# Two-block transformer kernel: five tail tiles in the feed-forwards, all downs two tiles back, norm transposes moved among the products

## What was changed

Five tiles instead of four are summed by token halves at the end of each feed-forward, with rings of five for the activations and the down weights (the fifth place of the weights lies over `gbo`). The lag between a tile's gate and up products and the down that follows them is two in all feed-forwards. The transposes of the first token half of the next stage move in front of the last tile's last down (after feed-forwards 0 to 3); those of the second half move into the middle of tile 1's token product. Some fills go. The first two weight splits of the stage behind feed-forwards 0 and 2 are made in the last two tiles, as in the others, and no longer inside the norm; in the norm, VectorE's split of the transposed first half comes before the sums of the second.

```diff
-TAIL = 4
-RING = 4
-DOWN_LAG = (2, 1)
+TAIL = 5
+RING = 5
+DOWN_LAG = (2, 2)
...
+        at_gbo = -(-nc.sbuf_base // 32) * 32
         gbo = sb("gbo", [P, M, D])
+        hi_dn = [over(f"hi_dn{i}", ...) for i in range(4)] + [over("hi_dn4", D, at_gbo)]
+        lo_dn = [over(f"lo_dn{i}", ...) for i in range(4)] + [over("lo_dn4", D, at_gbo + 4 * D)]
...
             def gate_up_tokens(...):
                     if turned is not None and k == KD // 2:
                         turn_products(turned)
+                    if norm_turned is not None and k == KD // 2:
+                        turn(x, norm_turned, 1)
...
-            def ffn(f, i, src):
+            def ffn(f, i, src, turned_next=None):
                 tail = range(FFN_TILES[f] - TAIL, FFN_TILES[f])
-                turn(src, i, 0)
                 idle = 6 + tile_no(f, 0) % 2
-                fill(idle, 4)
+                if f % 2:
+                    fill(idle, 2)
+                else:
+                    turn(src, i, 0)
+                    fill(idle, 4)
...
                     gate_up_tokens(f, 0, 0, i)
-                    gate_up_tokens(f, 1, 0)
+                    gate_up_tokens(f, 1, 0, norm_turned=i)
                     fill(idle, 1)
-                    turn(src, i, 1)
-                    fill(idle, 4)
                     gate_up_tokens(f, 0, 1, i)
                     gate_up_tokens(f, 1, 1, turned=tile_no(f, 0))
                     down(f, 0, 0)
                     turn_products(tile_no(f, 1))
                     down(f, 0, 1)
                 lag = DOWN_LAG[f > 0]
                 for j in range(BY_TOKENS if f else 0, FFN_TILES[f]):
                     gate_up(f, j, i if j == 0 else None)
                     if lag <= j < tail[0] + lag:
                         for m in range(M):
                             down(f, j - lag, m)
                 for m in range(M):
                     for j in tail:
+                        if m == 1 and j == tail[-1] and turned_next is not None:
+                            turn(x, turned_next, 0)
                         down(f, j, m)
...
             def first_projections(l):
-                turn(x, i, 0)
-                fill(7, 4)
+                fill(7, 2)
                 token_half(c, 0, bank[0][:, 0:WCOLS], i)
...
 # ScalarE, norm: the split of the next stage's tile 1 goes
-                    if m == 0 and i in (2, 5):
-                        weights_high(CHUNK_NO["ffn", i // 2 + i % 2, 1])
 # ScalarE and VectorE, ffn: the last two tiles split what follows, in all feed-forwards
-                    if follows and j < tiles - (2 if f in (0, 2) else 1):
+                    if follows and j < tiles - 1:
                         weights_high(CHUNK_NO["ffn", f, j] + 2)      # VectorE: weights_low
...
 # VectorE, norm
                 for m in range(M):
-                    if m == 0 and i in (2, 5):
-                        weights_low(CHUNK_NO["ffn", i // 2 + i % 2, 0])
+                    if m == 1 and i != LAST:
+                        turned_low(i, 0)
                     for h in range(2):
                         add(i, m, h)
                     centre(i, m)
-                    if m == 1 and i != LAST:
-                        turned_low(i, 0)
-                        if i in (2, 5):
-                            weights_low(CHUNK_NO["ffn", i // 2 + i % 2, 1])
                     normalize(i, m)
```

More of the change, by code:

```diff
@@ L270, in program @@
         hi_out2, lo_out2 = over("hi_out2", KD * WCOLS, at_proj), over("lo_out2", KD * WCOLS, at_proj + 4 * KD * WCOLS)
-        hi_dn = [over(f"hi_dn{i}", D, (at_down, at_proj)[i // 2] + 4 * D * (i % 2)) for i in range(RING)]
-        lo_dn = [over(f"lo_dn{i}", D, (at_down, at_proj)[i // 2] + 4 * (KD * WCOLS + D * (i % 2))) for i in range(RING)]
         act32 = sb("act32", [P, 2, S])
@@ L290, in program @@
         rs = sb("rs", [P, M])
+        at_gbo = -(-nc.sbuf_base // 32) * 32
         gbo = sb("gbo", [P, M, D])
+        hi_dn = [over(f"hi_dn{i}", D, (at_down, at_proj)[i // 2] + 4 * D * (i % 2)) for i in range(4)] + [over("hi_dn4", D, at_gbo)]
+        lo_dn = [over(f"lo_dn{i}", D, (at_down, at_proj)[i // 2] + 4 * (KD * WCOLS + D * (i % 2))) for i in range(4)] + [over("lo_dn4", D, at_gbo + 4 * D)]
         ones = sb("ones", [P, 1])
@@ L899, in turn_products, with gate_up_tokens @@
                 i.then_inc(act_turned.sem, act_turned.one(g))
-            def gate_up_tokens(f, j, m, event=None, turned=None):
+            def gate_up_tokens(f, j, m, event=None, turned=None, norm_turned=None):
                 g, c = tile_no(f, j), CHUNK_NO["ffn", f, j]
@@ L1110, in tensor_program @@
                     out_part(m, h, 1)
-            ffn(0, 1, n)
+            ffn(0, 1, n, 2)
             def first_projections(l):
@@ L1357, in tensor_program @@
             for l in range(LAYERS):
-                ffn(1 + 2 * l, 2 + 3 * l, x)
+                ffn(1 + 2 * l, 2 + 3 * l, x, 3 + 3 * l)
                 mixers(l)
-                ffn(2 + 2 * l, 4 + 3 * l, x)
+                ffn(2 + 2 * l, 4 + 3 * l, x, 5 + 3 * l if l + 1 < LAYERS else None)
         def scalar_program(act):
@@ L1502, in ffn @@
                     if follows and j == tiles - 1:
-                        weights_high(CHUNK_NO["ffn", f, j] + (1 if f in (0, 2) else 2))
+                        weights_high(CHUNK_NO["ffn", f, j] + 2)
                     for jd in downs_after(f, j):
@@ L1963, in ffn @@
                         prod_low.sem, prod_low.one(g))
-                    if follows and j == tiles - 1 and f not in (0, 2):
+                    if follows and j == tiles - 1:
                         weights_low(CHUNK_NO["ffn", f, j] + 2)
```

## The program it belongs to

```python
# first block, feed-forward 0 (D_FF = 2688: 21 tiles of 128)
h = rmsnorm(x, norm_ffn)
gate = causal_dwconv(h @ ffn_w_gate, ffn_conv_w, ffn_conv_b)
x = x + (gelu(gate) * (h @ ffn_w_val)) @ ffn_w_down
# second block, per layer: feed-forwards 1, 2 and 3, 4 (D_FF = 2816: 22 tiles)
x = layer_norm(alpha * x + 0.5 * swiglu(x, w_gu[l, 0], w_down[l, 0]))
x = layer_norm(alpha * x + token_mixers(x))
x = layer_norm(alpha * x + 0.5 * swiglu(x, w_gu[l, 1], w_down[l, 1]))
```

## The kernel as it stood

| what | value |
|---|---|
| time, median of 3 runs | 1371.44 us (1369.67 to 1371.88) |
| profiled execution: its own time | 1369.14 us |
| profiled execution: span in the trace | 1367.7 us |
| TensorE products (PE) busy | 1332.6 us, 97% of the span |
| VectorE (DVE) busy | 893.4 us, 65% |
| ScalarE (ACT) busy | 754.5 us, 55% |
| chain that ended last: share of PE, DVE, ACT | 77%, 11%, 8% |
| mean granted TensorE clock | 0.997 of full speed |

### One profiled run, no edit

How to read it: one execution, slowest core, us unless ns; L and a number is a source line. 1 busy time by engine, 2 the same in 40 slices (tenths; PEclk the granted TensorE clock), 3 DMA queues, 4 the chain that set the end, 5 groups by cost and what they waited for, 6 DMA issues and landing times.

```text
span 1367.7 us, 20216 instructions
## 1 busy us (share of the span) xinstructions
PE 1332.6 (97%) x8047; PEld 1152.7 (84%) x8047; DVE 893.4 (65%) x1329; ACT 754.5 (55%) x1216; POOL 80.4 (6%) x132
## 2 busy tenths in 40 slices
PE   7999999999999999999999999999999999999997
PEld 6888788887888889888888888888889887888886
DVE  5887776776665567465766657666667465765565
ACT  6776555555555554655555555655554655555553
POOL 2121000000000002400000000000001500000000
PEclk9999999999999999999999999999999999999999
DMA  7334576664866654233576665766655333476660
GB/s 236 124 124 150 153 223 207 195 204 123 246 186 191 195 155 143 93 124 95 158 243 187 185 189 151 225 198 192 186 159 147 104 124 93 129 233 198 195 196 34
DMA packets 294958, 228.90 MB, mean 167 GB/s; under 512 B 13247, under 2 KB 271442, under 8 KB 294866
## 3 DMA queue, kind: packets, MB, share of 16 engines
q1 hardware_dynamic: 294850, 227.62, 54.9%
q10 hardware_dynamic: 16, 0.00, 0.0%
HBM read 226.54 MB, written 1.05 MB: 166 GB/s over the span
## 4 chain that ended last, share of the span: by engine, by line
PE 77%; DVE 11%; ACT 8%; issue 2%; DMA 2%; POOL 0%; SPq 0%; DVEq 0%; ACTq 0%
PE bank L887 21%; PE bank L804 12%; PE bank L805 12%; PE bank L806 12%; PE bank L890 11%; DVE lo_gu L1766 4%; ACT hi_gu L1372 3%; PE bank L1275 3%; DVE lo_dn L1771 2%; PE bank L1244 2%; DVE conv L1950 1%; PE bank L1255 1%; DMA st_dn<-in_ffn_w_down 1%; ACT conv L1488 1%; DVE xT L1781 1%
## 5 line engine op out<-in xcount | busy, mean ns | idle before, releaser
L887 PE MATMUL bank<-xT,hi_gu 128*128 128x512 f32 x1616 | 404.7, 392 | 4.9 <-DVE lo_gu L1766 4.7
L1766 DVE TENSOR_TENSOR lo_gu<-st_gu,hi_gu 128x2048 fp32r<-128x2048 f32 (+1 forms) x145 | 322.6, 2228 | 100.6 <-ACT hi_gu L1372 100.6
L887 PEld LDWEIGHTS bank<-xT,hi_gu 128*128 128x128 f32 x1616 | 295.4, 189 | 65.7 <-DVE lo_gu L1766 7.9
L1372 ACT ACTIVATE hi_gu<-st_gu 128x2048 fp32r<-128x2048 f32 (+2 forms) x146 | 269.8, 1853 | 0.4 <-DMA st_gu<-in_w_in 0.3
L890 PEld LDWEIGHTS bank<-xT,lo_gu 128*128 128x128 f32 x1616 | 221.1, 191 | 15.9
L890 PE MATMUL bank<-xT,lo_gu 128*128 128x256 f32 x1616 | 225.8, 283 | 0.0
L804 PE MATMUL bank<-hi_dn,actTh 128*128 128x512 f32 x436 | 171.5, 393 | 0.0
L805 PE MATMUL bank<-lo_dn,actTh 128*128 128x512 f32 x436 | 170.8, 392 | 0.0
L806 PE MATMUL bank<-hi_dn,actTl 128*128 128x512 f32 x436 | 169.7, 389 | 0.0
L1953 DVE TENSOR_TENSOR act<-act,bank 128x256 f32<-128x256 f32 x101 | 42.5, 421 | 172.8 <-ACT act L1495 172.8
L1379 ACT ACTIVATE hi_dn<-st_dn 128x1024 fp32r<-128x1024 f32 x109 | 114.1, 1056 | 68.3 <-DMA st_dn<-in_ffn_w_down 68.3
(11 more groups left out here) (294 smaller groups left out, 1821.5 us busy)
## 6 DMA issues: line engine op xcount, KB each, us to landing
st_gu<-in_ffn_w_gu SPq DMA_DIRECT2D x176, 512.0 KB, 5.2
st_dn<-in_ffn_w_down SPq DMA_DIRECT2D x109, 512.0 KB, 6.4
st_gu<-in_w_in SPq DMA_DIRECT2D x23, 1024.0 KB, 5.3
st_gu<-in_w_out SPq DMA_DIRECT2D x24, 512.0 KB, 4.2
st_gu<-in_ffn_w_gate SPq DMA_DIRECT2D x21, 512.0 KB, 4.2
st_gu<-in_ffn_w_val SPq DMA_DIRECT2D x21, 512.0 KB, 5.6
st_gu<-in_w_in SPq DMA_DIRECT2D x10, 512.0 KB, 4.1
gb<-in_ln_g SPq DMA_DIRECT2D x6, 512.0 KB, 7.0
```

Of the source, the lines that this page charges most:

```text
L887: pe.matmul(b[:, :], hv[:, w, k, :], xT[:, k, :, :].rearrange("p a b -> p (a b)"), start=k == 0, stop=k == KD - 1, skip_group_check=True)
L1372: i = act.activation(high, staged, ACT.Copy)
L1766: i = dve.tensor_tensor(low, staged, high.bitcast(F32), ALU.subtract)
```

## Measured

The kernel now needs 0.77% more time.

| what | before | after |
|---|---|---|
| time, median | 1370.77 us (4 runs) | 1381.18 us (4 runs, 1380.07 to 1382.01) |
| ratio | | 1.0077, 95% interval 1.0064 to 1.0089: 8.8 to 12.2 us slower |
| profiled execution: time, span | 1369.14 us, 1367.7 us | 1380.45 us, 1379.0 us |
| TensorE products busy, records | 1332.6 us, 8047 | 1341.6 us, 8071 |
| mean granted TensorE clock | 0.997 | 0.997 |

A forecast was written before the change was run, and what follows sets the result against it. TensorE, busy for 97% of the span, was taken as the bound. Sum: 1371.4 + 11.0 (repeated downs) + 4 (feed-forward 0's end) - 6 (seams) = about 1380.5 us, between 1375.5 and 1385.5.

The forecast's parts named there:

- The strongest way to the other side: Repeated down fills TensorE waits on split weights, seams give all they have: near 1366 us; chance 0.04 faster by over 0.2%.
- The end of feed-forward 0: Fifth tail tile: tile 19 waits about 2.75 us, and the next stage's split joins the closing chain; about +4 us.
- The seams: First transpose to next product: 2.37 us becomes about 1.3 us; second token block saves as much at best; -6 us overall.
- the second token block's transposes: At the seams, they save as much as the first at best, less where VectorE's norm has not come that far.
- the largest term: Feed-forwards 1 to 4: tile 0's down runs ahead of the loop and again in it; four times 2.75 us, +11.0 us.

## Looking back

### Why the prediction was right, and which terms were mis-sized

**The main cause: four down products that run twice.** The lag between a tile's products and the down behind them went from one to two in feed-forwards 1 to 4, but these run tile 0's down ahead of the loop, and the loop, which starts at tile 2, then ran it again. The prediction put this at four times 2.75 us, 11.0 us. It holds in both directions: adding only that repeated down to the old kernel took it from 1371.13 to 1382.89 us, 11.8 us more, and the changed kernel without it took 1372.60 us against 1381.18 us, 8.6 us less. Cut just in front of the loop of each of these feed-forwards, the profile has four stretches that hold one repeated down each; without it they became 2.70, 2.71, 2.62 and 2.69 us shorter, 10.72 us together. The whole measured difference between the medians is 10.4 us. All else in the change, measured with each down run once, comes to 1.5 us (-0.1 to 2.9), which is not told from nothing.

What hides such a slip is the start flag: at tile 0 the product overwrites the banks instead of adding. The Trainium skill says in "PSUM — Partial Sum Buffer", section "The four PSUM rules", that a matmul with the first flag clears the written bits of its region and overwrites; no run here looks at those bits. The trace shows the slip as a count: 452 products of a kind where 109 tiles need 436.

**The strongest way to the other side did not hold.** It was that the repeated down fills waits for split weights. Without it, tile 3's gate and up products in feed-forward 1 began at 358.17 us, directly behind tile 2's, with no wait, and none of the four stretches gave back more than 0.13 us of a down's 2.75 us.

**The end of feed-forward 0: right mechanism, the size known only roughly.** The prediction gave +4 us for a fifth tail tile in front of a round of ScalarE and VectorE, with a split moved into it. The round stayed at 8.33 us a tile, tile 19 got a new wait of 2.47 us, and the down taken from in front of it came back in the tail. The longer tail alone, in feed-forward 0 of the old kernel, cost 2.1 us (0.7 to 3.3). Putting the whole end back in the changed kernel with downs once took it from 1372.60 to 1368.76 us, 3.8 us. The profiles give less: from the low part of tile 19 to the loop of feed-forward 1 it is 1.3 us for the tail alone and 1.9 us (48.35 against 46.48) for the whole end. The moved split was not run by itself.

**The seams: too much was forecast.** This is the step that failed: "over all seams I estimate -6 us". With every down run once and feed-forward 0's end as before, the kernel was 1.9 us faster (0.7 to 3.2). Outside feed-forward 0 the changed kernel with downs once differs from the one before by 0.00, -1.84, -0.04 and +0.37 us in the four stretches; the last of them has no seam, and came out 0.29 us longer also where only feed-forward 0's tail was edited. The seam behind feed-forward 0 gave 0.43 us where that end was as before. So only the seam from feed-forward 2 to 3 gave much; how its 1.84 us divide between transposes, longer tail and moved splits was not run.

For the first half of the tokens the forecast held at the three later seams. The time from the first transpose to the next product was to shrink from 2.37 us to about 1.3 us, and the first token product came 0.93, 1.05 and 0.95 us sooner after the last cut (at 172.12, 172.12 and 172.15 us with downs once, at 173.05, 173.17 and 173.10 us before). What failed is that the second token block's transposes would save as much again. At the two seams to the mixers the second half gave all of it back; the order of VectorE's work in the norm accounts for it in the traces, though that order was not run by itself. Before, VectorE added the second half's sums ahead of splitting the transposed first half; now it splits first. The timeline of DVE of the kernel before, then of the changed one:

```profile
517.74 0.69 DVE L1788 SCALAR_TENSOR_TENSOR x<-x,bank 128x512 f32<-128x512 f32 x1
...
519.21 1.28 DVE L1781 TENSOR_TENSOR xT<-bank,xT 128x512 fp32r<-128x512 f32 x2
...
522.40 1.42 DVE L1833 SCALAR_TENSOR_TENSOR x<-n,rs,gb 128x512 f32<-128x512 f32 x2
```

```profile
522.66 1.29 DVE L1784 TENSOR_TENSOR xT<-bank,xT 128x512 fp32r<-128x512 f32 x2 [1.30 <-ACT xT L1389]
523.87 0.68 DVE L1791 SCALAR_TENSOR_TENSOR x<-x,bank 128x512 f32<-128x512 f32 x1
...
527.75 1.42 DVE L1836 SCALAR_TENSOR_TENSOR x<-n,rs,gb 128x512 f32<-128x512 f32 x2
```

From the start of the split to the end of the normed second half it was 4.61 us (523.82 - 519.21) and is now 6.51 us (529.17 - 522.66). At the seam from feed-forward 2 to 3 the change also takes a weight split of 2.28 us out of this chain; there the same distance went from 6.82 to 6.51 us. TensorE starts sooner on the first half, reaches the second transposes sooner, and waits there. The timeline of PE, before and after:

```profile
520.03 0.35 PE L804 MATMUL bank<-hi_gu,xT 128*128 128x256 f32 x1 [0.60 <-DVE xT L1781]
...
523.64 1.04 PE L814 MATMUL bank<-ident,x 128*128 128x128 f32 x8
524.43 0.32 PE L804 MATMUL bank<-hi_gu,xT 128*128 128x160 f32 x1
```

```profile
523.90 0.47 PE L805 MATMUL bank<-hi_gu,xT 128*128 128x256 f32 x1
...
526.97 0.82 PE L821 MATMUL bank<-zeros 128*128 128x512 bf16 x3
528.55 1.32 PE L815 MATMUL bank<-ident,x 128*128 128x128 f32 x8 [0.76 <-DVE x L1836]
529.63 0.32 PE L805 MATMUL bank<-hi_gu,xT 128*128 128x160 f32 x1
```

The product behind the second transposes (529.63 against 524.43 us) starts 5.20 us later than before. Of that, 2.10 us was there at the start of the loop and 2.74 us is the repeated down; the remaining 0.36 us is a loss, where the first product of the seam (523.90 against 520.03 us) had still gained 0.97 us.

So the largest term was right, and that the sum came out within 1 us is in part luck. The seams gave about 2 us of the 6 forecast; the end of feed-forward 0 cost 2 to 4 us where 4 were forecast, which may cancel a part; and the sum began at 1371.4 us where the kernel before has a median of 1370.77 us over all its runs. Forecast were 9 us more, measured 10.4. Whether the moved split of feed-forward 0's end costs anything by itself stays open.

### What to carry to other kernels

When a loop's lag changes, list which items its first and last passes touch against what runs ahead of and behind the loop, and compare the count of each kind of product with what the sizes need: a product that starts its bank anew can be repeated without leaving any other trace than its time. A product taken from between two tiles saves nothing there if the tile behind it waits for another engine: a wait opens in its place, and the product is paid again later. A seam shortened for one half of the tokens gained here only where the chain for the other half did not grow.

### What the runs showed that was not expected

A round of two engines without slack did not win back a loss. In feed-forward 0 the low parts of the weights begin 8.33 us apart, which is also TensorE's time for a tile (5.58 us of gate and up products and 2.75 us of down). In the profile of the changed kernel with downs run once, one such step took 9.58 us (276.20 to 285.78) where the changed kernel's took 8.63 us; all later ones were 8.33 us again or a little more. The long step came from a transfer: ScalarE, about to round a tile's down weights, waited 2.43 us for them, where it waited 1.48 us in the changed kernel and 0.81 us in the kernel before, whose step stayed at 8.32 us. The execution was 0.76 us behind the changed kernel's at the start of that step, and none of this was made up: the last tile's down starts 1.81 us later (326.42 against 324.61), behind a wait of 1.84 us instead of 0.27 us. ScalarE's rows, changed and then with downs run once, and TensorE's row of the latter:

```profile
277.19 1.06 ACT L1384 ACTIVATE hi_dn<-st_dn 128x1024 fp32r<-128x1024 f32 x1 [1.48 <-DMA st_dn<-in_ffn_w_down]
```

```profile
278.90 1.06 ACT L1384 ACTIVATE hi_dn<-st_dn 128x1024 fp32r<-128x1024 f32 x1 [2.43 <-DMA st_dn<-in_ffn_w_down]
```

```profile
326.42 0.51 PE L805 MATMUL bank<-hi_dn,actTh 128*128 128x512 f32 x1 [1.84 <-DVE actTl L1960]
```

Waits of like length did not have like effects on the TensorE clock. Windows of the changed kernel (from:to us; length, then each engine's busy us and records; then granted clock, DMA share and GB/s), behind the wait that ended at 303.08 us, then around the one that ended at 311.41 us:

```profile
305.00:308.00 3.00, 3.00 (x19) 2.64 (x18) 1.68 (x4) 1.93 (x4) 0.00 (x0) 1.00 1.06 298
308.50:310.50 2.00, 0.42 (x4) 0.22 (x2) 1.44 (x1) 2.00 (x4) 0.00 (x0) 1.00 0.00 0
310.80:313.00 2.20, 1.59 (x6) 1.33 (x7) 2.20 (x4) 0.00 (x0) 0.00 (x0) 0.94 0.10 27
313.00:315.00 2.00, 2.00 (x9) 1.73 (x8) 1.12 (x3) 0.74 (x2) 0.00 (x0) 0.50 1.06 309
```

After 2.47 us of waiting the clock stayed at the upper of its two levels (1.00); after the next wait of 2.48 us it fell to 0.50 in the stretch from 313 to 315 us, the lower level, 1.2 of 2.4 GHz. A tile's gate half took 4.22 us there (311.41 to 315.63) and 2.89 us behind the first wait (303.08 to 305.97). With the longer tail alone it was the other way round: 4.36 us behind the first wait, of 2.49 us. The Trainium skill's "TensorE: Matmul & The Clock Gate", section "What's actually happening", names the same two levels, and this trace agrees.
